# Differential attention on one core: input projections as three float32r passes, weights loaded by projection

**Trace summary.** The page is one execution under the profiler, slowest core; times in us unless marked ns, Lnnn a source line. Parts: engine busy times, 40 slices in busy tenths (PEclk is TensorE's granted clock), DMA queues, the critical chain, the costliest instruction groups (busy, mean ns, idle before and its releaser), DMA issues. The chain is left out here.

```text
span 4308.0 us, 92500 instructions
## 1 busy us (share of the span) xinstructions
PE 4086.3 (95%) x40712; PEld 3576.3 (83%) x40712; DVE 2453.1 (57%) x3847; ACT 1657.5 (38%) x2921; POOL 154.9 (4%) x131
## 2 busy tenths in 40 slices
PE   6999999997999998999999989999999999989999
PEld 5778777776777776899998668999999999658998
DVE  5556666553422333666665466656576665646777
ACT  3434443332334444433332334333353333334443
POOL 0111111100000000000000030000000000020000
PEclk9999999999999999999999999999999999999999
DMA  4000000004254443121111011121112112111232
GB/s 163 24 14 28 27 27 27 27 29 188 107 202 157 160 169 142 59 74 74 69 69 73 20 57 59 69 76 62 72 52 73 69 60 78 63 57 69 99 108 79
DMA packets 75745, 337.01 MB, mean 78 GB/s; under 512 B 4689, under 2 KB 41938, under 8 KB 46930
## 3 DMA queue, kind: packets, MB, share of 16 engines
q1 hardware_dynamic: 75346, 331.09, 21.1%
HBM read 326.62 MB, written 4.46 MB: 77 GB/s over the span
## 5 line engine op out<-in xcount | busy, mean ns | idle before, releaser
L876 PE MATMUL banks<-x_hi,w_hi 128*128 128x384 f32 (+1 forms) x2496 | 806.7, 323 | 13.3 <-ACT ffn_tiles L987 6.3
L878 PE MATMUL banks<-x_hi,w_lo 128*128 128x384 f32 (+1 forms) x2496 | 802.7, 322 | 0.0
L877 PE MATMUL banks<-x_lo,w_hi 128*128 128x384 f32 (+1 forms) x2496 | 802.7, 322 | 0.0
L964 ACT CAST w_hi<-landing_all 128x512 fp32r<-128x512 f32 x768 | 457.6, 619 | 323.0 <-DVE landing_all L1063 300.0
L1055 DVE TENSOR_TENSOR w_lo<-landing_all,w_hi 128x512 fp32r<-128x512 f32 x768 | 515.5, 683 | 50.8 <-ACT w_hi L964 50.4
L876 PEld LDWEIGHTS banks<-x_hi,w_hi 128*128 128x128 f32 x2496 | 471.6, 189 | 23.5 <-DVE x_lo L1152 11.3
L877 PEld LDWEIGHTS banks<-x_lo,w_hi 128*128 128x128 f32 x2496 | 471.7, 189 | 0.3
L878 PEld LDWEIGHTS banks<-x_hi,w_lo 128*128 128x128 f32 x2496 | 471.7, 189 | 0.0
L876 PE MATMUL banks<-g_hi,w_hi 128*128 128x384 f32 (+1 forms) x1232 | 421.3, 342 | 0.0
L877 PE MATMUL banks<-g_lo,w_hi 128*128 128x384 f32 (+1 forms) x1232 | 421.3, 342 | 0.0
L878 PE MATMUL banks<-g_hi,w_lo 128*128 128x384 f32 (+1 forms) x1232 | 421.2, 342 | 0.0
(11 more groups left out here) (450 smaller groups left out, 7102.1 us busy)
## 6 DMA issues: line engine op xcount, KB each, us to landing
landing_all<-in_w SPq DMA_DIRECT2D x132, 1024.0 KB, 4.8
arena_first<-in_ada_w SPq DMA_DIRECT2D x44, 2048.0 KB, 7.8
weight_ring_first<-in_rw_pair SPq DMA_DIRECT2D x32, 512.0 KB, 5.6
weight_ring_first<-in_da_head SPq DMA_DIRECT2D x8, 2048.0 KB, 12.4
landing_all<-in_w_in SPq DMA_DIRECT2D x12, 1024.0 KB, 4.8
weight_ring_first<-in_ada_w SPq DMA_DIRECT2D x4, 2048.0 KB, 11.4
landing_all<-in_w_out SPq DMA_DIRECT2D x8, 1024.0 KB, 4.8
x_res<-in_x_t SPq DMA_DIRECT2D x2, 2048.0 KB, 12.1
```

Source lines behind the costliest of these rows:

```text
L876: mm(o, wh, xh, start=first, stop=False, skip_group_check=onto)
L877: mm(o, wh, xl, start=False, stop=False, skip_group_check=onto)
L878: return mm(o, wl, xh, start=False, stop=last, skip_group_check=onto)
L964: nc.scalar.copy(SH[:, q % RING], raw(q)).then_inc(whi.h, 1)
```

**Timings so far.**

| what | value |
| --- | --- |
| median of three runs | 4328.11 us |
| the profiled execution: its own time, its span | 4309.84 us, 4308.0 us |
| TensorE busy over the span | 4086.3 us (95%) |
| VectorE, ScalarE, GpSimd busy | 2453.1 us, 1657.5 us, 154.9 us |
| the attention stage (first and last projection product of it, by the trace) | from 1168.1 to 1672.6 us |
| 1310 to 1370 us, inside the stage: busy TensorE, VectorE, ScalarE | 60.00, 19.23, 26.25 us of 60 |
| the same stretch: granted TensorE clock, DMA share | 1.00, 0.47 |

**Computes.**

```python
def diff_mixer(h, hc, i, w_in, ...):          # h: 512 x 1024, hc: 256 x 1024
    ...
    proj = h @ w_in
    q = apply_axial_rope(rms_norm(proj[..., :DA_QW].reshape(B, T, DA_HEADS, 2, DA_HEAD), qn), cos, sin)
    k = apply_axial_rope(rms_norm(proj[..., DA_QW:2 * DA_QW].reshape(B, T, DA_HEADS, 2, DA_HEAD), kn), cos, sin)
    v = proj[..., 2 * DA_QW:2 * DA_QW + DA_VW].reshape(B, T, DA_HEADS, DA_VHEAD)
    g = proj[..., 2 * DA_QW + DA_VW:]
    ...
        kvc = hc @ w_in[:, DA_QW:2 * DA_QW + DA_VW]
    kc = rms_norm(kvc[..., :DA_QW].reshape(B, Lc, DA_HEADS, 2, DA_HEAD), kn)
    vc = kvc[..., DA_QW:].reshape(B, Lc, DA_HEADS, DA_VHEAD)
    k_all = jnp.concatenate([kc, k], axis=1)
    v_all = jnp.concatenate([vc, v], axis=1)
    y = diff_finish(diff_attention_blocks(q, k_all, v_all, lam), g, subln, lam_init, w_out)
```

**Change tried.** The normalised input HN is split into XH (float32r head, by ScalarE) and XL (remainder, even tiles by VectorE, odd tiles by GpSimd), once, as the stage starts. The weights of each head are split into WH (ScalarE) and WL (VectorE) in four parts of 128 columns: K, Q, V, gate. Every projection product becomes three float32r passes; their order in the stage is the same, and the shares in `pull` are scaled. The two context tiles of V are passes of 128 columns. The landing buffer for raw weights is single, and is filled by three transfers a head (K, Q, V with gate), each as soon as the last head's products of the same projection are done. The transfers of the next stage's first weights (`da_out`) move from the start of the stage to its end.

```diff
@@ sync
-                def head_weights(i):
-                    sp.wait_ge(vg_done.h, vg_done.at(i - 2, NB))
-                    sp.dma_start(W[i % 2], self.dram["da_head"][i]).then_inc(w_ready[i % 2].h, 16)
+                def head_weights(i, n):
+                    if i < HEADS:
+                        done, count = ((k_done, 1), (q_done, 1), (vg_done, NB))[n]
+                        cols = (COLS[0], COLS[1], slice(2 * P, 4 * P))[n]
+                        sp.wait_ge(done.h, done.at(i - 1, count))
+                        sp.dma_start(W[:, :, cols], self.dram["da_head"][i][:, :, cols]).then_inc(w_ready[n].h, 16)
...
                         ada_weights(EARLY + QT * i + q)
-                        if q == 0 and i + 2 < HEADS:
-                            head_weights(i + 2)
+                        if q == 1:
+                            head_weights(i + 2, 0)
+                            head_weights(i + 2, 1)
+                        elif q == 3:
+                            head_weights(i + 2, 2)
@@ tensor
+                def triple(o, wh, wl, xh, xl, kt):
+                    mm(o, wh, xh, start=kt == 0, stop=False)
+                    mm(o, wh, xl, start=False, stop=False)
+                    return mm(o, wl, xh, start=False, stop=kt == KT - 1)
...
-                            ins = mm(bank(6, T)[:, c0:c0 + n], w[:, kt, P:2 * P], HN[:, kt, c0:c0 + n], start=kt == 0, stop=kt == KT - 1)
+                            ins = triple(bank(6, T)[:, c0:c0 + n], WH[:, kt, COLS[0]], WL[:, kt, COLS[0]], XH[kt][:, c0:c0 + n], XL[:, kt, c0:c0 + n], kt)
...
-                        ins = mm(bank(6), w[:, kt, 0:P], HN[:, kt, 0:LAT], start=kt == 0, stop=kt == KT - 1)
+                        ins = triple(bank(6), WH[:, kt, COLS[1]], WL[:, kt, COLS[1]], XH[kt][:, 0:LAT], XL[:, kt, 0:LAT], kt)
...
                         for kt in range(KT):
-                            ins = mm(bank(6 + t % 2)[:, 0:n], HN[:, kt, t * P:t * P + P], w[:, kt, 256:256 + n], start=kt == 0, stop=kt == KT - 1)
+                            ins = triple(bank(6 + t % 2, n), XH[kt][:, s], XL[:, kt, s], WH[:, kt, 2 * P:2 * P + n], WL[:, kt, 2 * P:2 * P + n], kt)
@@ scalar
+                def head(i, n):
+                    act.wait_ge(w_ready[min(n, 2)].h, w_ready[min(n, 2)].at(i, 16))
+                    nc.scalar.copy(WH[:, :, COLS[n]], W[:, :, COLS[n]]).then_inc(w_hi.h, 1)
...
+                head(0, 0)
                 for k in range(KT):
                     act.wait_ge(hat_ready.h, hat_ready.at(0, k + 1))
                     for c, (c0, n) in enumerate(BOTH):
                         ins = nc.scalar.activation(HN[:, k, c0:c0 + n], HN[:, k, c0:c0 + n], ACT.Identity, bias=shift[:, k, c:c + 1])
                     ins.then_inc(hn_ready.h, 1)
+                    act.wait_ge(hn_ready.h, hn_ready.at(0, k + 1))
+                    nc.scalar.copy(XH[k], HN[:, k]).then_inc(x_hi.h, 1)
+                for n in range(1, 4):
+                    head(0, n)
...
                     if not last:
                         deviations(i + 1)
+                    if i + 2 < HEADS:
+                        head(i + 2, 0)
+                        head(i + 2, 1)
+                    if not last:
                         take_vg(i + 1, 0)
                     take_values(i, 1)
@@ gpsimd
+                for k in range(1, KT, 2):
+                    pool.wait_ge(x_hi.h, x_hi.at(0, k + 1))
+                    nc.gpsimd.tensor_tensor(XL[:, k], HN[:, k], XH[k].bitcast(F32), ALU.subtract).then_inc(x_lo[1].h, 1)
@@ vector
+                def remainder(i, n):
+                    dve.wait_ge(w_hi.h, w_hi.at(i, n + 1))
+                    tt(WL[:, :, COLS[n]], W[:, :, COLS[n]], WH[:, :, COLS[n]].bitcast(F32), ALU.subtract).then_inc(w_lo.h, 1)
```

More of the change, by code:

```diff
@@ L231 @@
     "y_back": "max_ready",
+    "da_w_ready2": "am_done",
+    "da_x_hi": "am_masked",
+    "da_x_lo": "as_done",
+    "da_w_hi": "as_ready",
+    "da_w_lo": "block_ready",
+    "da_x_lo_odd": "bonus_ready",
     "x_sums_made": "streams_ready",
@@ L2115, in diff_attention @@
         O, On = (t.rearrange("p (q n) -> p q n", n=P) for t in (O, On))
-        W = [self.ring[:, s * 4096:s * 4096 + 4096].rearrange("p (k n) -> p k n", n=512) for s in range(2)]
+        W = self.ring[:, 0:4096].rearrange("p (k n) -> p k n", n=512)
+        at_ring, landing = KT * T, 44672
+        WLt, WHt, first, second, XLt = self.overlay("attention", [
+            ("da_w_lo", 4096, at_ring), ("da_w_hi", 4096, at_ring + 4096), ("da_x_hi", 4 * T, at_ring + 8192), ("da_x_hi2", 4 * T, landing),
+            ("da_x_lo", KT * T, 0)])
+        WL, WH = (t.rearrange("p (k n) -> p k n", n=512) for t in (WLt, WHt))
+        XH, XL = [(first, second)[k // 4][:, T * (k % 4):T * (k % 4) + T] for k in range(KT)], self.x3(XLt)
+        COLS = (slice(P, 2 * P), slice(0, P), slice(2 * P, 3 * P), slice(3 * P, 4 * P))
         lamv, lprod, lrow = lams[0:1, 0:256], lams[0:1, 256:384], lams[0:1, 384:392]
@@ L2135, in diff_attention @@
         lam_ready = sig("lam_ready")
-        w_ready = [sig(f"da_w_ready{s}", 16) for s in range(2)]
+        w_ready = [sig(f"da_w_ready{n}", 16) for n in range(3)]
+        x_hi, w_hi, w_lo = sig("da_x_hi"), sig("da_w_hi", 4), sig("da_w_lo", 4)
+        x_lo = [sig("da_x_lo"), sig("da_x_lo_odd")]
         k_done, q_done, vg_done = sig("k_projected"), sig("q_projected"), sig("vg_projected", NB)
@@ L2164, in _ @@
                 sp.dma_start(rope, self.dram["tables"][:, at:at + n_rope]).then_inc(lam_loaded.h, 16)
[L2165 to L2168, removed]
+                ada_weights(0)
                 sp.wait_ge(hat_ready.h, hat_ready.at(0, KT))
                 sp.dma_start(self.x3(self.X)[:, :, LAT:T], self.dram["ctx2_t"]).then_inc(context_loaded.h, 16)
+                head_weights(1, 0)
+                ada_weights(1)
+                head_weights(1, 1)
+                for n in range(2, EARLY):
+                    ada_weights(n)
+                head_weights(1, 2)
                 for i in range(HEADS):
@@ L2173, in _ @@
                         ada_weights(EARLY + QT * i + q)
-                        if q == 0 and i + 2 < HEADS:
-                            head_weights(i + 2)
+                        if q == 1:
[3 more added lines that the diff above has]
+                            head_weights(i + 2, 2)
+                sp.wait_ge(vg_done.h, vg_done.at(HEADS - 1, NB))
+                for n in range(2):
+                    self.prefetch(sp, n, self.dram["da_out"][n].rearrange("p k n -> p (k n)"))
                 sp.wait_ge(context_loaded.h, context_loaded.at(0, 16))
@@ L2179, in _ @@
             def _(pe):
+                def triple(o, wh, wl, xh, xl, kt):
+                    mm(o, wh, xh, start=kt == 0, stop=False)
+                    mm(o, wh, xl, start=False, stop=False)
+                    return mm(o, wl, xh, start=False, stop=kt == KT - 1)
                 def projections(i):
-                    w = W[i % 2]
-                    pe.wait_ge(w_ready[i % 2].h, w_ready[i % 2].at(i // 2, 16))
                     if i:
                         pe.wait_ge(vg_copied.h, vg_copied.at(i - 1, NB))
+                    pe.wait_ge(w_lo.h, w_lo.at(i, 1))
                     for c0, n in BOTH:
@@ L2187, in projections @@
                             if i == 0 and c0 == 0:
-                                pe.wait_ge(hn_ready.h, hn_ready.at(0, kt + 1))
-                            ins = mm(bank(6, T)[:, c0:c0 + n], w[:, kt, P:2 * P], HN[:, kt, c0:c0 + n], start=kt == 0, stop=kt == KT - 1)
+                                pe.wait_ge(x_lo[kt % 2].h, x_lo[kt % 2].at(0, kt // 2 + 1))
+                            ins = triple(bank(6, T)[:, c0:c0 + n], WH[:, kt, COLS[0]], WL[:, kt, COLS[0]], XH[kt][:, c0:c0 + n], XL[:, kt, c0:c0 + n], kt)
                             if (c0, kt) == (LAT, KT - 1):
                                 ins.then_inc(k_done.h, 1)
-                            yield n / 597
+                            yield n / 740
+                    pe.wait_ge(w_lo.h, w_lo.at(i, 2))
                     pe.wait_ge(k_copied.h, k_copied.at(i, 1))
                     for kt in range(KT):
-                        ins = mm(bank(6), w[:, kt, 0:P], HN[:, kt, 0:LAT], start=kt == 0, stop=kt == KT - 1)
+                        ins = triple(bank(6), WH[:, kt, COLS[1]], WL[:, kt, COLS[1]], XH[kt][:, 0:LAT], XL[:, kt, 0:LAT], kt)
                         if kt == KT - 1:
                             ins.then_inc(q_done.h, 1)
-                        yield 0.86
+                        yield 0.69
                     pe.wait_ge(q_copied.h, q_copied.at(i, 1))
@@ L2204, in projections @@
                     yield 2.2
+                    pe.wait_ge(w_lo.h, w_lo.at(i, 3))
                     for t in range(NB):
+                        if t == 0:
+                            pe.wait_ge(w_lo.h, w_lo.at(i, 4))
                         if t == 1:
@@ L2209, in projections @@
```

(72 more changed lines are left out.)

**Estimate beforehand.** The prediction took TensorE to bound the attention stage. Projections 10 us more with narrow passes at the upper bound, start 8 and ScalarE's waits 3 summed to 21 us more, 4349 us; it stated 4347 us, range 4306 to 4364.

**After the run.** Run time stayed within half a per cent, down by 0.26%.

The changed kernel takes 4315.77 us (median of ten runs, 4311.28 to 4329.40) against 4328.40 us of the kernel before (ten runs): 0.9974 of it, 95% interval 0.9965 to 0.9984, 12.6 us less. The forecast was slower.

The account below looks back on a forecast made before the run.

Parts of the forecast that it names:

- What bounds the stage: Attention stage: TensorE busy for all 60 us from 1310 to 1370 us at clock 1.00; projection time moves the end one for one.
- Products of 512 and 256 columns: Per head, three passes: K 10.5 to 8.4 us, Q 7.0 to 5.5, V with gate 14.0 to 11.5; 6.1 less.
- The context's V: V of the context, per head: 48 passes of 128 columns, each between 0.11 and 0.23 us; 1.8 to 7.3 us more.
- the higher price: Context's V: 0.23 us a pass, as a whole fp32 product; 11 us, 7.3 more a head; held likelier, 6 in 10.
- the forecast's lower price: Context's V: 0.11 us a pass, the spacing of fp32 half records; 5.5 us, 1.8 more a head.
- 23 us less: Whole kernel with 128-column passes at the lower bound: 34 - 8 - 3 = 23 us less, 4305 us.
- 21 us more: Whole kernel with 128-column passes at the upper bound: 10 + 8 + 3 = 21 us more, 4349 us.
- Sum of a head: Projections per head: gains 4.2 us or loses 1.2; over eight heads, 34 us less or 10 more.
- The start: Stage start: ScalarE also copies each tile's head, remainder and weight splits behind; 8 us more before first head's K is done.
- ScalarE's wait for weights: Steady part: waits for head i + 2's K and Q weights precede copies releasing transposes; 0 to 2 us a head, 3 in all.
- the forecast's other terms: Whole kernel, beside the narrow-pass price: 6.1 us less a head from wider products, 8 more at the start, 3 for ScalarE's waits.

Follow-up runs that it names:

- second profile of the changed kernel: Changed kernel run and profiled again with no edit, beside the kernel before on the same chip: 4313.95 us, 0.9973 of before.

**Why the prediction was wrong.**

- **What bounds the stage.** The step said TensorE, busy all the time at full clock, so that cheaper products move the end one for one. Right: before the change every full head took 64.85 us, and with the weight splits moved behind the copy that TensorE needs five of six took 60.89 us. That difference is the sum of the changes in TensorE's own blocks, 3.95 us.
- **Products of 512 and 256 columns: 6.1 us less a head.** 0.23 and 0.12 us a pass, as forecast. Read from start to start in one head, K went from 10.52 to 8.62 us, Q from 6.96 to 5.67, V with gate from 14.19 to 11.95: 5.4 less. The sum was high by 0.7, partly because the first passes of a block take longer (from 1492.10 to 1492.67 us two passes of 512 columns take 0.57 us, not 0.46).
- **The context's V: the step that failed.** A pass of 128 columns was priced between 0.11 and 0.23 us, and the higher price was held likelier, "narrowing a pass need not keep the rate of the wide ones". It takes 0.11 us. Records with 128 stationary columns to load take as long when only 2 columns are streamed (0.108 us), which the trace of the kernel before already showed, and widening the passes to 256 columns costs 0.01 us each, 0.46 us a head, instead of doubling them. The 48 passes take 5.8 us against 3.7 in fp32: a plain product in their place gave 1.7 us a head back, near the 1.8 of the forecast's lower price. This one choice turned a forecast of 23 us less into 21 us more.
- **Sum of a head.** Forecast at the lower price 4.2 us less; 3.95 in undisturbed heads. Start to start, the projection blocks themselves give 5.4 - 2.1 = 3.3 of it; the other 0.7 shows in the blocks just ahead of them (the rotations ahead of the context's V take 1.32 us instead of 1.72, the transposes ahead of three other blocks 0.1 less each).
- **The start: 8 us forecast, mis-sized.** The step had K of the first head done 8 us later. It was done 27.2 us after the reciprocal for the norm that stands ahead of the stage (second profile of the changed kernel), against 16.7: 10.5 later. The whole stretch from that norm to the 5th finished row of the modulation became 9.4 us longer, although it holds all products of head 0 and K and Q of head 1, which by the figures above are 3.95 + 1.9 + 1.3 = 7.2 us cheaper. So the start costs about 16.6 us.
  - Half of it the forecast had named. With the split of the input alone left out (three passes and weight splits kept) the kernel was 8.2 us faster and the stretch 8.2 us shorter. That is the chain of two ScalarE passes a tile, 2.03 us against 1.06, together with the lower clock that TensorE is granted while it waits for it (0.50 of full, 1.2 GHz; over the stretch 0.85, and 0.96 without the split). The clock alone is the small part: filler products that held it at 1.00 with the chain in place shortened the stretch by 1.5 us and did not make the kernel faster.
  - The other half, 8.4 us, it had not. It remains when the input is not split: TensorE is then idle for 9.1 us of the stretch, against 2.8 before the change. It waits 4.4 us for the modulation's 2 MB transfers (0.4 before the change) and 2.5 us for lambda, ahead of which the splits of the first head's weights stand on ScalarE (none before). These two were not taken apart by a run of their own, and some 2 us of this half show in no wait.
- **ScalarE's wait for weights: 3 us forecast.** Right in place and near in size: with the splits moved behind the copies that TensorE's transposes wait for, the heads went from 61.5 us on average to 60.9, 0.6 each over six.

The main cause of the measured 12.6 us: the head period on TensorE fell from 64.85 us to between 60.9 and 62.0, 20.3 us over six heads in the second profile of the changed kernel, because K, Q and V with gate cost 5.4 us a head less and the narrow passes of the context's V only 2.1 more (1.7 with the block ahead of them); 9.4 us of it were given back before the first full period, and 0.6 lie at the end, where versions with the same code differ by more (so 10.3 us is left by that profile). Had the narrow passes been priced by their measured 0.11 us, the forecast's other terms gave 4305 us, under the measured 4316 and just under the stated range of 4306 to 4364; what was missing is the start. That 4316 lies in the range is owed to this second miss, not to the terms that were added up.

**What to carry to other kernels.**

On these rows a float32r pass costs the larger of its streaming and its weight load: 0.23 us at 512 columns, 0.12 at 256, and 0.11 at 128 as at 2. Three passes beat the fp32 product at 512 and 256 columns (0.68 against 0.87 us, 0.36 against 0.44) and lose at 128 (0.33 against 0.23), so a projection whose narrow parts have no wide form may keep those in fp32 (the run that priced this multiplied the rounded operands). Look for rows with very few columns, such as a sum by a product with ones: they show the load's time before any narrow pass exists. And a split that runs free in the steady part is paid in full at the start of the stage, where nothing covers it, and anywhere in an in-order queue ahead of a copy that TensorE needs.

**What the runs showed of the hardware that was not expected.**

- TensorE's granted clock fell for some microseconds with TensorE busy throughout. With the context's V in fp32 it was 0.75 from 1335 to 1340 us in a window with 5.00 of 5 us busy; ahead of it stood 6 transposes and 20 half products of 2 columns (2.15 us). Over the versions there were 13 such falls in full heads, four of six with the context's V in fp32, two in the first profile of the changed kernel, none in the second and none before the change. Each hit the same place, the first tile of V with gate behind those 20 products, and made it 4.2 to 4.6 us long instead of 3.05, and the period up to 1.5 us longer (59.2 to 60.7, 60.9 to 62.4). The same products stand there in the heads without a fall, so they alone do not bring it about; what does stays open. The Trainium skill's page "TensorE: Matmul & The Clock Gate", section "What's actually happening", has the clock follow how busy the array has been; a busy record alone did not hold it here.
- The clock at the start of the stage answers to filler products as expected (0.50 to 1.00 from 1185 to 1190 us), but the stretch from the norm to the 5th row gained only 1.5 us and the kernel nothing: a clock row is not yet a time.
